# Keys loaded twice by DMA into a doubled layout, in place of one load and a VectorE copy

### What does this kernel compute?

```python
def block_attention(q, k, v, mix):
    ...
    kf = k.astype(F32) * (d ** -0.5)
    vf = v.astype(F32)

    def one_block(qi):
        s = jnp.einsum('bqhgcd,bkhcd->bhgcqk', qi.astype(F32), kf)
        p = jnp.einsum('bhgcqk,c->bhgqk', jax.nn.softmax(s, axis=-1), mix)
        return jnp.einsum('bhgqk,bkhe->bqhge', p, vf).astype(v.dtype)
...
    k_all = jnp.concatenate([apply_rope(k, cos, sin), ck.astype(k.dtype)], axis=1)
    v_all = jnp.concatenate([v, cv.astype(v.dtype)], axis=1)
```

### What was edited?

Each key tile is loaded by two transfers of the same source, one for each half of the doubled layout, straight into `kd`, which now has four slots instead of two. The single key buffer `k` and VectorE's copy are gone. TensorE waits for the two key transfers, ScalarE for the values' transfer alone, and SyncE loads a key slot again once TensorE has transposed it.

```diff
--- before.py
+++ after.py
@@ -1557,12 +1557,12 @@
 
         RING = 4
         kv_loaded = [self.sem(f"kv_loaded{i}") for i in range(RING)]
-        doubled, k_turned, k_hi, k_lo, v_hi, v_lo = (self.sem(x) for x in ("k_doubled", "k_turned", "k_hi", "k_lo", "v_hi", "v_lo"))
+        k_loaded = [self.sem(f"k_loaded{i}") for i in range(RING)]
+        k_turned, k_hi, k_lo, v_hi, v_lo = (self.sem(x) for x in ("k_turned", "k_hi", "k_lo", "v_hi", "v_lo"))
         cache_loaded, ctx_stored = self.sem("cache_loaded"), self.sem("ctx_kv_stored")
         with ExitStack() as s2:
             v = self.sb(s2, "v", [P, RING, VF])
-            k = self.sb(s2, "k", [P, RING, KW])
-            kd = self.sb(s2, "k_double", [P, 2, KH, 2, HD])
+            kd = self.sb(s2, "k_double", [P, RING, KH, 2, HD])
             ck = self.sb(s2, "cache_keys", [P, KH * P])
             cvt = self.sb(s2, "cache_values", [P, VF])
             NKBANK = KH // 4
@@ -1575,9 +1575,12 @@
                 def _(sync):
                     for t in range(NT):
                         if t >= RING:
-                            sync.wait_ge(doubled, t - RING + 1)
+                            sync.wait_ge(k_turned, t - RING + 1)
+                        twice = k_src(t).rearrange("p (h d) -> p h d", d=HD)
+                        for j in range(2):
+                            sync.dma_start(kd[:, t % RING, :, j], twice).then_inc(k_loaded[t % RING], 16)
+                        if t >= RING:
                             sync.wait_ge(v_lo, t - RING + 1)
-                        sync.dma_start(k[:, t % RING], k_src(t)).then_inc(kv_loaded[t % RING], 16)
                         sync.dma_start(v[:, t % RING], v_src(t)).then_inc(kv_loaded[t % RING], 16)
                         if t == RING - 1:
 
@@ -1589,17 +1592,7 @@
 
                 @block.vector
                 def _(dve):
-                    def double(t):
-                        dve.wait_ge(kv_loaded[t % RING], 32 * (t // RING + 1))
-                        if t >= 2:
-                            dve.wait_ge(k_turned, t - 1)
-                        twice = k[:, t % RING].rearrange("p (h d) -> p h d", d=HD)[:, :, None, :].broadcast_to([P, KH, 2, HD])
-                        nc.vector.tensor_copy(kd[:, t % 2], twice).then_inc(doubled, 1)
-
-                    double(0)
                     for t in range(NT):
-                        if t + 1 < NT:
-                            double(t + 1)
                         dve.wait_ge(v_hi, t + 1)
                         nc.vector.tensor_tensor(VLO[:, t], heads_of(v[:, t % RING]), VHI[:, t].bitcast(F32),
                                                 ALU.subtract).then_inc(v_lo, 1)
@@ -1618,7 +1611,7 @@
                 @block.scalar
                 def _(act):
                     for t in range(NT):
-                        act.wait_ge(kv_loaded[t % RING], 32 * (t // RING + 1))
+                        act.wait_ge(kv_loaded[t % RING], 16 * (t // RING + 1))
                         nc.scalar.activation(VHI[:, t], heads_of(v[:, t % RING]), ACT.Copy).then_inc(v_hi, 1)
                         act.wait_ge(k_turned, t + 1)
                         for j in range(NKBANK):
@@ -1630,12 +1623,12 @@
                 @block.tensor
                 def _(pe):
                     for t in range(NT):
-                        pe.wait_ge(doubled, t + 1)
+                        pe.wait_ge(k_loaded[t % RING], 32 * (t // RING + 1))
                         if t >= 2:
                             pe.wait_ge(k_lo, (t - 1) * NKBANK)
                         for h in range(KH):
                             mm = nc.tensor.transpose(kbank[:, t % 2, h // 4, h % 4],
-                                                     kd[:, t % 2, h].rearrange("p j d -> p (j d)"), self.ident)
+                                                     kd[:, t % RING, h].rearrange("p j d -> p (j d)"), self.ident)
                         mm.then_inc(k_turned, 1)
 
         (self.differential_queries if diff else self.grouped_queries)(src, KS, values)
```

### What did one profiled run look like?

How to read it: one execution, slowest core, us unless ns; L and a number is a source line. 1 busy time by engine, 2 the same in 40 slices (tenths; PEclk the granted TensorE clock), 3 DMA queues, 4 the chain that set the end, 5 groups by cost and what they waited for, 6 DMA issues and landing times. The chain is left out here.

```text
span 3630.0 us, 51330 instructions
## 1 busy us (share of the span) xinstructions
PE 3284.3 (90%) x17246; PEld 2880.6 (79%) x17246; DVE 1944.6 (54%) x3578; ACT 1164.3 (32%) x2694; POOL 1725.5 (48%) x1665
## 2 busy tenths in 40 slices
PE   7999864788889999999998968888888999999998
PEld 4888754577679999999987747777777999999998
DVE  4799646799532333332346768888853323333333
ACT  3311124577431110111013258888843111011100
POOL 2300047377314445544445358888821444554445
PEclk9999988799999999999999969999999999999999
DMA  5289220200211111111111220000021111111111
GB/s 202 93 287 291 94 93 27 89 18 13 99 35 53 42 46 35 35 58 40 40 59 66 74 71 16 18 17 14 6 99 41 49 45 40 35 44 48 40 40 53
DMA packets 128218, 232.89 MB, mean 64 GB/s; under 512 B 65088, under 2 KB 72384, under 8 KB 123456
## 3 DMA queue, kind: packets, MB, share of 16 engines
q1 hardware_dynamic: 128096, 231.33, 19.1%
HBM read 197.74 MB, written 34.34 MB: 64 GB/s over the span
## 5 line engine op out<-in xcount | busy, mean ns | idle before, releaser
L1037 POOL TENSOR_TENSOR x<-x,ff_gated 128x512 f32<-128x512 f32 x396 | 514.8, 1301 | 328.1 <-DVE ff_gated L1154 305.7
L1154 DVE TENSOR_TENSOR ff_gated<-ff_y_banks,gate_tokens 128x512 f32<-128x512 f32 x396 | 273.7, 691 | 407.0 <-PE ff_y_banks L1105 405.8
L1131 DVE TENSOR_TENSOR ff_silu<-ff_silu,ff_up_banks 128x384 f32<-128x384 f32 x132 | 72.6, 550 | 719.2 <-PE ff_up_banks L1074 719.2
L1031 POOL TENSOR_TENSOR odd_w_lo<-ff_raw,odd_w_hi 128x1024 fp32r<-128x1024 f32 x66 | 164.4, 2498 | 260.6 <-ACT odd_w_hi L972 260.6
L1031 POOL TENSOR_TENSOR ff_lo<-ff_raw,ff_hi 128x1024 fp32r<-128x1024 f32 x66 | 164.5, 2500 | 260.3 <-ACT ff_hi L972 260.3
L2157 POOL TENSOR_TENSOR probs<-probs,row_total 128x1152 f32<-128x1152 f32 (+1 forms) x144 | 276.1, 1917 | 11.3
L972 ACT ACTIVATE odd_w_hi<-ff_raw 128x1024 fp32r<-128x1024 f32 x66 | 69.0, 1061 | 558.6 <-PE ff_y_banks L1105 360.3
L972 ACT ACTIVATE ff_hi<-ff_raw 128x1024 fp32r<-128x1024 f32 x66 | 69.0, 1061 | 558.5 <-PE ff_y_banks L1105 360.3
L2356 DVE TENSOR_REDUCE chunk_minima<-score_banks 128x1 f32<-128x384 f32 (+1 forms) x400 | 211.2, 541 | 65.8 <-PE score_banks L2198 64.1
L2293 ACT ACTIVATE probs<-score_banks,minus_max 128x384 f32<-128x384 f32 (+1 forms) x400 | 224.5, 573 | 54.6 <-PE turn_banks L2215 31.3
L2372 DVE TENSOR_TENSOR pT_lo<-turn_banks,pT_hi 128x512 fp32r<-128x512 f32 x292 | 197.8, 686 | 12.5 <-ACT pT_hi L2304 8.9
(11 more groups left out here) (344 smaller groups left out, 9372.3 us busy)
## 6 DMA issues: line engine op xcount, KB each, us to landing
ff_raw<-in_w_ffn SPq DMA_DIRECT2D x132, 512.0 KB, 3.2
mod_block<-in_w_mod_rows SPq DMA_DIRECT2D x80, 512.0 KB, 5.0
scratch_mixer_in<-tile_out SPq DMA_DIRECT2D x90, 256.0 KB, 2.5
w_raw<-in_w_in_even SPq DMA_DIRECT2D x14, 1024.0 KB, 5.2
x<-in_x SPq DMA_DIRECT2D x18, 512.0 KB, 6.7
q_double<-scratch_mixer_in SPq DMA_DIRECT2D x72, 128.0 KB, 2.4
mod_raw<-in_w_mod SPq DMA_DIRECT2D x8, 1024.0 KB, 7.9
q_double<-scratch_mixer_in SPq DMA_DIRECT2D x72, 64.0 KB, 2.0
```

Of the source, the lines that this page charges most:

```text
L1031: pool.tensor_tensor(lo[:, u], raw[:, slot], hi[:, u].bitcast(F32), ALU.subtract).then_inc(lo_done, 1)
L1037: pool.tensor_tensor(self.x[:, t, cols], self.x[:, t, cols], y[:, m % YB], ALU.add).then_inc(added, 1)
L1154: nc.vector.tensor_tensor(y[:, m % YB], ybank[:, half], gate_rows[:, 0 if t == 0 else 1, half * 512:half * 512 + 512], ALU.mult).then_inc( ...
```

### How long did it take before?

| what | value |
|---|---|
| time, median of 3 (lowest to highest) | 3635.27 us (3633.11 to 3637.12) |
| profiled execution, its own time | 3632.11 us |
| its span | 3630.0 us |
| TensorE busy | 3284.3 us, 90% of the span |
| VectorE busy | 1944.6 us, 54% |
| ScalarE busy | 1164.3 us, 32% |
| GpSimd busy | 1725.5 us, 48% |
| DMA, hardware queues | 231.33 MB, 19.1% of 16 engines' span |
| doubling copies, 128x1024 and 128x512 | 9 + 9, 426 to 695 ns each |
| key block of differential attention, first load issued to last VectorE instruction's end | 634.55 to 665.40 us |
| key block of grouped-query attention, the same | 2092.80 to 2112.83 us |

### What was expected?

VectorE was taken to bound the differential loop before, the transfers after; 7 to 8 us there and 0 to 3 us in the grouped stage were summed to +9 us, giving 3644 us, range 3637 to 3652 us.

### Faster or slower?

The kernel needs nearly the same time, 0.32% more.

The changed kernel took 3645.57 us (median of 8 runs, 3642.69 to 3650.96); the kernel before, run beside it, took 3634.34 us (3631.77 to 3637.12). The ratio is 1.0032, 95% interval 1.0021 to 1.0043: slower by 11.2 us.

What follows compares the result with a forecast made beforehand.

Steps and rivals of the forecast that it cites:

- VectorE bounds the loop before: Differential key/value stage, steady loop before the change: VectorE work of about 2.67 us a tile sets the pace.
- the copies, 6.2 us over nine tiles, all lie on the path: Differential stage: removing VectorE's doubling copy, 0.69 us a tile, takes away 6.2 us over nine tiles.
- The forecast sum: Both stages together: differential 7 to 8 us later and grouped 0 to 3 us more, put at +9 us.
- the hope of getting 5 us back: Differential stage: if transfers keep up, the loop falls to VectorE's other work, 2.0 us a tile, giving 5 us back.
- Transfers of 256 B run at 225 GB/s, whole rows at 351 GB/s: DMA rates at full engines: 225 GB/s from the 256 B query loads, 351 GB/s from the stage's transfers before.
- 31.5 us of transfers in all: Differential stage after: keys 4.72 MB in 21.0 us, plus values, cache and context copies 3.67 MB in 10.5 us.
- The block for differential attention ends 7 to 8 us later: Differential key/value stage: would end near 673 us, where it ended at 665.4 us before.
- The last tile's landing: Differential stage: transfers start about 636.4 us and the last lands near 668 us.
- What follows the landing: End of differential stage: last tile and cached tile need 4.5 to 5.5 us more on TensorE, ScalarE and VectorE.
- The block for grouped attention takes 0 to 3 us more: Grouped key/value stage: half the keys, 16 to 19 us of transfers against 17 us now, so 0 to 3 us more.
- A closing barrier lets nothing be hidden: End of both stages: a barrier follows each, so nothing after them hides the added time.
- The way to the other side: Both stages: small packets run well above 225 GB/s, giving 5 and 3 us back, 3627 us; faster by over 0.2%: 0.08.

### Why was the prediction right?

The main cause: the doubled layout cuts every key transfer into 256 B packets, and twice as many bytes of keys in such packets take longer on one DMA queue than VectorE's whole loop did. Of the two short blocks that the change touches, each closed by a barrier, the one for differential attention has 8.4 MB to move. From 637 to 669 us it moved 8.0 MB of them at 250 GB/s with the engines 97.6% busy, and the block took 40.35 us in place of 30.85 us. With the same bytes by as many transfers in whole rows of 2 KB they moved at 381 GB/s and the block took 29.46 us. That is the whole loss of this block, isolated by one edit. It needs both parts: with each key tile loaded only once, in 256 B pieces, and the copy kept, the block took 33.73 us.

**VectorE bounds the loop before, and the copies, 6.2 us over nine tiles, all lie on the path.** Right that it bounds the loop, too large in size. With whole rows loaded twice and no copy the loop ran at 2.05 us a tile where it had run at 2.66 us, so a copy in the loop cost 0.61 us. Only seven of the nine stood between the splits of the keys; the first two ran before, while VectorE waited for loads. Some 4.3 us were on the path in this block, and not 6.2. The forecast sum does not use this term; the hope of getting 5 us back does.

**Transfers of 256 B run at 225 GB/s, whole rows at 351 GB/s; 31.5 us of transfers in all.** Right: the whole block showed 32.5 us of packet time on each engine. 225 GB/s over 16 engines is 18 ns for a packet of 256 B, and the nine tiles' 18,432 such packets make 20.7 us of it. The Trainium skill, "DMA: Bandwidth & Descriptors", section "Why small descriptors are slow (HBM only)", gives 8 cycles of data and about 3 of overhead for a packet of 256 B. By that rule a byte in a 256 B packet costs 1.3 times one in a 2 KB packet (11/8 against 67/64 cycles a beat, an estimate from that page that leaves out the 32 bytes of descriptor metadata for each operation, which it also names). The measured ratio is larger: 225 GB/s for the kernel before's query loads in 256 B pieces against 371 GB/s for whole rows (381 GB/s at 102.6% busy), 1.65 times.

**The block for differential attention ends 7 to 8 us later.** The size was 2 us short: it grew by 9.5 us. Two terms share that. The last tile's landing was put 33.5 us after the first load's issue, and its transposes began 34.4 us after it. What follows the landing was put at 4.5 to 5.5 us, and measured 5.9 us from the start of the last transposes, in the kernel before as well. The transfers also came less evenly than the sum has it. After the fourth tile came 1.3 MB of context copies and cache loads, the fifth tile's transposes began 9.3 us after the fourth's, and SyncE stood 5.3 us inside one issue. With these four transfers moved behind the last tile the block was 2.8 us shorter.

**The block for grouped attention takes 0 to 3 us more, because its 16 to 19 us of transfers would last about as long as it does (put at 17 us).** The size was right at the edge (3.1 us). The block before measured 20.03 us, not 17. The transfers measured 16.5 us of packet time in the 18 us from 2107 to 2125 us (91.6%), so the reason holds in part. What the prediction put at nothing is the cost of issuing. SyncE's three issues a tile, 0.98 us for the two of the keys and 0.50 us for the values, come every 1.57 us; the fifth tile is issued 8.7 us after the first, where it was 6.1 us before. With whole rows loaded twice, so as many issues but no small pieces, the block still grew by 1.5 us, about half of the loss; the doubled bytes have a part in that which was not separated. With every key transfer of the changed kernel cut in two, same packets and bytes, it grew from 23.08 to 29.69 us and the differential one not at all. But with the values' issues moved to ScalarE it stayed at 22.59 us, and SyncE's key issues took 0.75 us each in place of 0.49. So issuing and packet time lie close together here, and which of them ends last was not separated. With half of the key transfers issued by ScalarE, which relieves both, the block was back at 20.03 us.

**A closing barrier lets nothing be hidden.** Right: the two blocks together grew by 12.5 us in the profiled executions, the median time by 11.2 us.

**The way to the other side, small packets queued deep run well above 225 GB/s and the time falls to 3627 us.** The condition did not come true on one queue. It half came true on two: with the second key transfer of each tile issued by ScalarE the same packets moved at 301 GB/s, the differential block took 33.90 us and the kernel 3637.55 us, 8 us better than the changed kernel. Even then, and even with whole rows (3637.77 us), the kernel was not faster than before. With whole rows the differential block gained 1.4 us: of the time freed on VectorE, 2.8 us went into waiting for the fifth tile (4.85 us between two tiles in place of 2.05 us). The grouped block lost 1.5 us. The median was another 3.6 us longer than these two explain, and where that lies was not found.

Not settled: why moving only the values to ScalarE's queue gave 2.2 us in the differential block where moving half the keys gave 6.5 us. Of the 4.3 us between them 2.0 us are the first tile, whose transposes began 7.2 us and 5.2 us after the block's first load. The rest, 2.3 us, points the same way as the packets' time on the longer queue, 24.5 us in the one (59.8% of the 41 us from 637 to 678 us) and 19.8 us in the other (70.8% of 28 us), but that was not tried by itself. Nor was it separated whether a queue is held by its packets on the engines or by the making of the pieces when a transfer is issued: both grow with the number of pieces. Cutting the transfers in two rules out only a cost for each issue. What holds the queue for several microseconds near the fifth tile, while the engines run partly idle, is also open.

### What carries over to other kernels?

Before a copy on an engine is traded for a second load, count the new transfers' packets, not their bytes: 2,048 of 256 B a tile, 18 ns each on 16 engines, are 2.3 us, in place of a copy that cost 0.61 us in the loop. If the layout must be scattered, let the engine scatter it, or put the extra transfers on another issuer's queue, which here brought the kernel back near its old time (3637.55 us) and not below it. Count the issues as well: at 0.5 us on SyncE for each, three a tile in place of two, with twice the key bytes in whole rows, made a block of small tiles 1.5 us longer. What is issued in the middle of a stream (copies out, cache loads) delays the tile behind it; here moving it to the end gave 2 to 3 us in each block.

### What did the runs show that was not expected?

- A DMA share of 98% is not full throughput. One queue at 97.6% moved 250 GB/s; two queues with the same packets showed shares that add up to 108% and moved 301 GB/s. One queue alone also passed 100% (102.6% with whole rows, 110.7% from 639 to 649 us in the changed kernel), so the share is a sum of packet times and not a part of a whole. The Trainium skill, "DMA: Bandwidth & Descriptors", section "Issuing engines are not separate DMA queues", says that issuing from several engines saves only sequencer time, usually small. Here it took 6.5 us off a block whose time did not grow with twice as many key issues (39.74 us for 40.35).
- An issue on SyncE takes about 0.45 us for whole rows, 0.43 to 0.49 us for a tile of 128 KB in 256 B pieces and 0.56 to 0.63 us for one of 256 KB. In the differential block SyncE stood in a single issue for up to 5.3 us, with no semaphore involved. With the values off its list the key issues grew from 0.63 to 1.26 us each in the first four tiles and 1.61 us in the others, so such a wait shows at whatever transfer comes next. That the queue was full then is our reading; no row shows its depth.
- A stage ahead of the change, the same in all kernels, moved the start of the first block between 632.0 and 639.4 us from one profiled execution to another (7.4 us), two thirds of the effect that was measured. One profiled execution of each kernel shows the sign of such an effect, but not its size: their spans differ by 16.6 us, the medians by 11.2 us.
